# One software pipeline for the KV and the Q/gate projections of an encoder block

### What is the reference?

```python
h = rms_norm(x, norm_mix[l])
z = h @ w_in[l]
aq, ak, av, bq, bk, bv, ga, gb = split_cols(z)
...
aq = apply_rope(rms_norm(aq, q_norm_a[l]), ang_axial)
ak = apply_rope(rms_norm(ak, k_norm_a[l]), ang_axial)
oa = gqa_attention(aq, ak, av)              # 8 query heads, 2 KV heads
...
bq, bk = apply_rope(bq, ang_1d), apply_rope(bk, ang_1d)
ob = diff_attention(bq, bk, bv, lam)        # softmax(q1 k1) - lam * softmax(q2 k2), 4 heads
ob = rms_norm(ob, subln_b[l]) * (1.0 - lambda_init)
y = jax.nn.sigmoid(ga) * (oa @ w_proj_a[l]) + jax.nn.sigmoid(gb) * (ob @ w_proj_b[l])
x = x + y @ w_out[l]
h = rms_norm(x, norm_ffn[l])
x = x + (jax.nn.silu(h @ w_gate_ffn[l]) * (h @ w_up_ffn[l])) @ w_down_ffn[l]
return rms_norm(x, norm_final)
```

### What was edited?

The weights of Q and of the gates go into U2 (a buffer that attention fills later), and their loads are issued at the start, behind that of w_kv. The barrier between the phases and the second set of front-end buffers are gone: one pipeline of 80 tiles runs the KV functions for T < 64 and the Q/gate functions for T >= 64. The gate groups become a stage of their own (p1b_Bg), which is emitted behind the normalization's transposition and xnT copy (p1b_A2) and no longer ahead of it. The copy of the transposed Q moves from ACT to DVE.

```diff
--- before.py
+++ after.py
@@ -303,19 +303,24 @@
                             E.wait(sc, v)
 
         ALL = [PE, ACT, DVE, POOL, SP]
+        Wq = U2[:, 0:8192].rearrange("p (c n) -> p c n", c=8)
+        Wg = U2[:, 8192:24576].rearrange("p (c n) -> p c n", c=8)
+        B_Wq, B_Wg = mkbuf("Wq"), mkbuf("Wg")
 
         with ExitStack() as es1:
             F = phase_front(es1, "p1")
             Wkv = es1.enter_context(nc.sbuf_tensor("Wkv", [128, 8, 1280], BF16))
             B_Wkv = mkbuf("Wkv")
             emit_dma(POOL, B_Wkv.dsem, Wkv[:], wview(w_kv), writes=[B_Wkv])
+            emit_dma(POOL, B_Wq.dsem, Wq, wview(w_q), writes=[B_Wq])
+            emit_dma(POOL, B_Wg.dsem, Wg, wview(w_g), writes=[B_Wg])
             tabt = [es1.enter_context(nc.sbuf_tensor(f"tabt{i}", [128, 256], F32)) for i in range(NTAB)]
             B_tab = [mkbuf(f"tabt{i}") for i in range(NTAB)]
             t1 = es1.enter_context(nc.sbuf_tensor("t1", [128, 512], F32))
             t2 = es1.enter_context(nc.sbuf_tensor("t2", [128, 512], F32))
-            sqs = es1.enter_context(nc.sbuf_tensor("sqs", [128, 128], F32))
+            sqs = es1.enter_context(nc.sbuf_tensor("sqs", [128, 512], F32))
             kg = es1.enter_context(nc.sbuf_tensor("kg", [128, 128], F32))
-            hs = es1.enter_context(nc.sbuf_tensor("hs", [128, 8], F32))
+            hs = es1.enter_context(nc.sbuf_tensor("hs", [128, 24], F32))
             B_t = (Buf(), [Buf(), Buf()])
             B_kg, B_hs, B_sqs = Buf(), Buf(), Buf()
             kpost = [es1.enter_context(nc.sbuf_tensor(f"kpost{i}", [128, 640], BF16)) for i in range(2)]
@@ -389,30 +394,11 @@
                                      vst[s4][:, :, 130 + h * 128:130 + (h + 1) * 128]) for h in range(4)],
                                    reads=[B_vst[s4]], writes=[B_vscr[g4 % 2]])
 
-            pipeline(64, [load1, p1_A1, p1_C1, p1_B, p1_A2, p1_C2], [0, 2, 5, 4, 3, 6])
-            B_p1_all = ([F["B_junk"], B_t[0], B_kg, B_hs, B_sqs, B_Wkv] + B_t[1] + F["B_xt"] + F["B_st"] + F["B_xn"] + F["B_xnT"] + B_tab
-                        + B_kpost[0] + B_kpost[1] + B_kst + B_vst)
-        barrier(B_p1_all, ALL)
-
-        qT_all = U1
-        with ExitStack() as es1:
-            F = phase_front(es1, "p1b")
-            Wq = es1.enter_context(nc.sbuf_tensor("Wq", [128, 8, 1024], BF16))
-            Wg = es1.enter_context(nc.sbuf_tensor("Wg", [128, 8, 2048], BF16))
-            B_Wq, B_Wg = mkbuf("Wq"), mkbuf("Wg")
-            emit_dma(POOL, B_Wq.dsem, Wq[:], wview(w_q), writes=[B_Wq])
-            emit_dma(POOL, B_Wg.dsem, Wg[:], wview(w_g), writes=[B_Wg])
-            tabt = [es1.enter_context(nc.sbuf_tensor(f"tabq{i}", [128, 256], F32)) for i in range(NTAB)]
-            B_tab = [mkbuf(f"tabq{i}") for i in range(NTAB)]
-            t1 = es1.enter_context(nc.sbuf_tensor("q_t1", [128, 512], F32))
-            t2 = es1.enter_context(nc.sbuf_tensor("q_t2", [128, 512], F32))
-            sqs = es1.enter_context(nc.sbuf_tensor("q_sqs", [128, 512], F32))
+            qT_all = U1
             qg = es1.enter_context(nc.sbuf_tensor("qg", [128, 512], F32))
-            hs = es1.enter_context(nc.sbuf_tensor("q_hs", [128, 24], F32))
             ee = [es1.enter_context(nc.sbuf_tensor(f"ee{i}", [128, 512], F32)) for i in range(2)]
             B_ee = [Buf(), Buf()]
-            B_t = (Buf(), [Buf(), Buf()])
-            B_qg, B_hs, B_sqs = Buf(), Buf(), Buf()
+            B_qg = Buf()
             qpost = [es1.enter_context(nc.sbuf_tensor(f"qpost{i}", [128, 1024], BF16)) for i in range(2)]
             B_qpost = [[Buf(), Buf()] for _ in range(2)]
             gst = [es1.enter_context(nc.sbuf_tensor(f"gst{i}", [128, 2048], BF16)) for i in range(2)]
@@ -423,26 +409,36 @@
             Gs = [PS[1][:, 0:512], PS[3][:, 0:512]]
             B_Gs = [PSB[1][0], PSB[3][0]]
 
...
+            def load1b(T):
+                t = T - 64
+                emit_dma(SP, F["B_xt"][T % NXT].dsem, F["xt"][T % NXT][:], x_own.ap()[t * 128:(t + 1) * 128, :], writes=[F["B_xt"][T % NXT]])
+                emit_dma(SP, B_tab[T % NTAB].dsem, tabt[T % NTAB][:], tab_own.ap()[t * 128:(t + 1) * 128, :], writes=[B_tab[T % NTAB]])
+
...
+            def p1b_B(T):
+                t = T - 64
+                i = T % 2
+                xnT = F["xnT"][T % NXNT]
+                B_xnT = F["B_xnT"][T % NXNT]
                 Z, B_z = Zs[i], B_Zs[i]
                 fns = []
                 for c in range(8):
                     fns.append(lambda e, c=c: e.matmul(Z[:, 0:512], lhsT=xnT[:, c, :], rhs=Wq[:, c, 0:512], start=(c == 0), stop=(c == 7)))
                     fns.append(lambda e, c=c: e.matmul(Z[:, 512:1024], lhsT=xnT[:, c, :], rhs=Wq[:, c, 512:1024], start=(c == 0), stop=(c == 7)))
                 emit_group(PE, fns, reads=[B_xnT, B_Wq], writes=B_z)
+
+            def p1b_Bg(T):
+                t = T - 64
+                i = T % 2
+                xnT = F["xnT"][T % NXNT]
+                B_xnT = F["B_xnT"][T % NXNT]
                 for q in range(4):
                     G, B_g = Gs[q % 2], B_Gs[q % 2]
                     emit_group(PE, [(lambda e, c=c, q=q, G=G: e.matmul(G, lhsT=xnT[:, c, :], rhs=Wg[:, c, q * 512:(q + 1) * 512],
@@ -455,27 +451,33 @@
                          reads=[B_e], writes=[B_gst[i]])
                 emit_dma(SP, B_gst[i].dsem, g_scr.ap()[t * 128:(t + 1) * 128, :], gst[i][:], reads=[B_gst[i]], writes=[B_gscr])
 
...
-            def p1b_C2(t):
-                i = t % 2
+            def p1b_C2(T):
+                t = T - 64
+                i = T % 2
                 emit_group(PE, [(lambda e, b=b: e.transpose(pKT_ap[:, b * 128:(b + 1) * 128], qpost[i][:, b * 128:(b + 1) * 128], ident[:]))
                                 for b in range(8)], reads=B_qpost[i] + [B_c2], writes=[B_pKT])
-                emit(ACT, lambda e: e.activation(out=qT_all[:, :, t * 128:(t + 1) * 128], in_=pKT_ap.rearrange("p (b n) -> p b n", b=8), func=AF.Copy),
+                emit(DVE, lambda e: e.tensor_copy(qT_all[:, :, t * 128:(t + 1) * 128], pKT_ap.rearrange("p (b n) -> p b n", b=8)),
                      reads=[B_pKT], writes=[B_U1])
 
-            pipeline(16, [load1b, p1b_A1, p1b_C1, p1b_B, p1b_A2, p1b_C2], [0, 2, 5, 4, 3, 6])
-            B_p1b_all = ([F["B_junk"], B_t[0], B_qg, B_hs, B_sqs, B_Wq, B_Wg] + B_t[1] + F["B_xt"] + F["B_st"] + F["B_xn"] + F["B_xnT"] + B_tab
-                         + B_qpost[0] + B_qpost[1] + B_gst + B_ee)
-        barrier(B_p1b_all, ALL)
+            def both(f_kv, f_q):
+                return lambda T: (f_kv(T) if T < 64 else (f_q(T) if f_q is not None else None)) if (f_kv is not None or T >= 64) else None
+
+            pipeline(80, [both(load1, load1b), both(p1_A1, p1b_A1), both(p1_C1, p1b_C1), both(p1_B, p1b_B), both(p1_A2, p1b_A2),
+                          both(None, p1b_Bg), both(p1_C2, p1b_C2)], [0, 2, 5, 4, 3, 4, 6])
+            B_p1_all = ([F["B_junk"], B_t[0], B_kg, B_hs, B_sqs, B_Wkv, B_qg, B_Wq, B_Wg] + B_t[1] + F["B_xt"] + F["B_st"] + F["B_xn"] + F["B_xnT"] + B_tab
+                        + B_kpost[0] + B_kpost[1] + B_kst + B_vst + B_qpost[0] + B_qpost[1] + B_gst + B_ee)
+        barrier(B_p1_all, ALL)
         if debug:
             B_dbg = mkbuf("dbg")
```

More of the change, by code:

```diff
@@ L424, in build_program, with p1b_A1, p1b_A2 @@
             B_Gs = [PSB[1][0], PSB[3][0]]
[L426 to L436, removed]
-                i = t % 2
-                xnT = F["xnT"][t % NXNT]
-                B_xnT = F["B_xnT"][t % NXNT]
+            def load1b(T):
+                t = T - 64
+                emit_dma(SP, F["B_xt"][T % NXT].dsem, F["xt"][T % NXT][:], x_own.ap()[t * 128:(t + 1) * 128, :], writes=[F["B_xt"][T % NXT]])
+                emit_dma(SP, B_tab[T % NTAB].dsem, tabt[T % NTAB][:], tab_own.ap()[t * 128:(t + 1) * 128, :], writes=[B_tab[T % NTAB]])
+            def p1b_A1(T):
+                t = T - 64
+                rmsnorm_1(F, T, gmix_b)
+            def p1b_A2(T):
+                t = T - 64
+                rmsnorm_2(F, T, pT_ap, B_pT)
+            def p1b_B(T):
[3 more added lines that the diff above has]
+                B_xnT = F["B_xnT"][T % NXNT]
                 Z, B_z = Zs[i], B_Zs[i]
@@ L456, in p1b_B, with p1b_C1 @@
                 emit_dma(SP, B_gst[i].dsem, g_scr.ap()[t * 128:(t + 1) * 128, :], gst[i][:], reads=[B_gst[i]], writes=[B_gscr])
-            def p1b_C1(t):
-                i = t % 2
+            def p1b_C1(T):
+                t = T - 64
+                i = T % 2
                 Z, B_z = Zs[i], B_Zs[i]
-                tb_, B_tb_ = tabt[t % NTAB], B_tab[t % NTAB]
+                tb_, B_tb_ = tabt[T % NTAB], B_tab[T % NTAB]
                 rq = head_rs(Z[:, 0:512], 8, sqs, hs, [B_z[0]], B_sqs, B_hs)
```

### What does the profiler show before the change?

The page is one execution under the profiler, slowest core; times in us unless marked ns, Lnnn a source line. Parts: engine busy times, 40 slices in busy tenths (PEclk is TensorE's granted clock), DMA queues, the critical chain, the costliest instruction groups (busy, mean ns, idle before and its releaser), DMA issues.

```text
span 3976.5 us, 54366 instructions; the slowest of 8 cores (3958.8 to 3976.5 us)
## 1 busy us (share of the span) xinstructions
PE 3330.9 (84%) x15524; PEld 1197.5 (30%) x15744; DVE 1676.6 (42%) x2500; ACT 2642.4 (66%) x3438; POOL 27.6 (1%) x35
## 2 busy tenths in 40 slices
PE   4777737769999999999978888788888869689998
PEld 2444413322222222222222222222222214334443
DVE  3666624420101111111576666766666645311212
ACT  3666627769898999998877888778887752211111
POOL 0000000000000000000000000000000000000000
PEclk9999969989999999999999999999999979899999
DMA  5666662120000000000100100100000024475332
GB/s 124 145 122 130 137 123 72 66 106 1 1 1 1 1 1 1 1 1 1 43 1 1 43 1 1 43 1 1 1 1 1 1 66 147 119 114 88 93 54 80
DMA packets 125786, 192.06 MB, mean 48 GB/s; under 512 B 48448, under 2 KB 93632, under 8 KB 124096
## 3 DMA queue, kind: packets, MB, share of 16 engines
q1 hardware_dynamic: 92496, 146.63, 14.0%
q0 software_dynamic: 33008, 41.95, 6.7%
HBM read 184.32 MB, written 46.17 MB: 58 GB/s over the span
## 4 chain that ended last, share of the span: by engine, by line
PE 66%; DVE 13%; ACT 9%; issue 5%; DMA 5%; another core or an unknown queue 0%; DVEq 0%; ACTq 0%; SPq 0%; POOL 0%; POOLq 0%
PE ps L609 16%; PE ps L533 8%; PE ps L539 7%; PE ps L540 6%; PE ps L534 5%; PE ps L541 5%; PE ps L803 4%; PE ps L806 4%; DVE l_f L560 3%; ACT p_sb L616 2%; ACT p1junk L246 2%; DVE p1xn L252 2%; DMA p4x<-x_scr 2%; PE ps L704 1%; PE ps L729 1%
## 5 line engine op out<-in xcount | busy, mean ns | idle before, releaser
L616 ACT ACTIVATE p_sb<-ps 128x1024 bf16<-128x1024 f32 x2048 | 1985.7, 1063 | 347.9 <-PE ps L610 132.9
L609 PE MATMUL ps<-U,kTs 64*128 64x512 bf16 x2048 | 799.0, 390 | 176.6 <-ACT p_sb L616 122.8
L546 DVE TENSOR_TENSOR accL<-accL,p_sb 128x512 f32<-128x512 f32 x1008 | 697.9, 692 | 354.7 <-ACT p_sb L616 336.8
L610 PE MATMUL ps<-U,kTs 64*128 64x512 bf16 x2048 | 812.6, 397 | 0.0
L609 PEld LDWEIGHTS ps<-U,kTs 64*128 64x128 bf16 x2048 | 190.4, 93 | 1093.0 <-issue 1093.0
L533 PE MATMUL ps<-p_sb,Vs 128*65 128x512 bf16 x1024 | 424.2, 414 | 21.7 <-DVE o_f L555 17.6
L540 PE MATMUL ps<-p_sb,Vs 128*128 128x512 bf16 x1019 | 395.7, 388 | 17.3 <-PE ps L610 15.5
L534 PE MATMUL ps<-p_sb,Vs 128*65 128x512 bf16 x1024 | 397.9, 389 | 0.0
L541 PE MATMUL ps<-p_sb,ones_b 128*128 128x512 bf16 x1024 | 396.7, 387 | 0.3
L539 PE MATMUL ps<-p_sb,Vs 128*128 128x512 bf16 x926 | 368.7, 398 | 21.7 <-DVE l_f L559 21.4
L555 DVE COPY o_f<-ps 65x1024 f32<-65x1024 f32 x16 | 19.5, 1221 | 807.2 <-PE ps L534 807.2
(11 more groups left out here) (151 smaller groups left out, 3135.5 us busy)
## 6 DMA issues: line engine op xcount, KB each, us to landing
p1xt<-x_all SPq DMA_DIRECT2D x64, 512.0 KB, 7.6
kT_scr<-kst SPq DMA_DIRECT2D x80, 128.0 KB, 4.1
kTs<-kT_scr SPq DMA_DIRECT2D x5, 2048.0 KB, 8.9
Wgs<-w_gate POOLq DMA_DIRECT2D x10, 1024.0 KB, 8.4
Wus<-w_up POOLq DMA_DIRECT2D x10, 1024.0 KB, 12.8
tabt<-tab_all SPq DMA_DIRECT2D x64, 128.0 KB, 6.4
vB_scr<-vst SPq DMA_DIRECT2D x64, 128.0 KB, 7.2
p1bxt<-x_own SPq DMA_DIRECT2D x16, 512.0 KB, 4.7
```

The lines of the kernel that those rows point to most:

```text
L546: emit(DVE, lambda e: e.tensor_tensor(out=accL1[:], in0=accL1[:], in1=P[:, 0:512], op=ALU.add), reads=[B_p[g % NPB], B_acc], writes=[B_acc])
L609: lambda e: e.matmul(Sg[:, 0:512], lhsT=kTs[s][0:64, kt * 128:(kt + 1) * 128], rhs=q0, start=True, stop=True),
L610: lambda e: e.matmul(Sg[:, 512:1024], lhsT=kTs[s][64:128, kt * 128:(kt + 1) * 128], rhs=q1, start=True, stop=True),
L616: emit(ACT, lambda e: e.activation(out=p_sb[g % NPB][:], in_=Sg[:], func=AF.Exp, scale=0.125), reads=B_S[sl], writes=[B_p[g % NPB]])
```

### How fast was the old version?

| | |
|---|---|
| Timed runs | median 4223.19 us (3987.04 to 4379.47, 3 runs) |
| Profiled execution | 3977.51 us; span 3976.5 us on the slowest core, 3958.8 to 3976.5 us over the cores |
| Busy over the span | PE 84%, ACT 66%, DVE 42%, POOL 1% |
| Busy from 440 to 520 us (KV tiles, 80 us) | PE 58.00, DVE 50.60, ACT 49.46 us |
| Busy from 520 to 580 us (seam, 60 us) | PE 10.88, DVE 11.07, ACT 9.95 us |
| Busy from 620 to 720 us (Q/gate tiles, 100 us) | PE 77.29, DVE 43.14, ACT 71.69 us |
| Chain that ended last, over the span | PE 66%, DVE 13%, ACT 9%, issue 5%, DMA 5% |

### What was predicted before the run?

It took the kernel as bound by no one busy engine, but by weight waits between phases and PE and ACT taking turns. From 3987 us, 99 sooner less 8 for the stream left about 3896; predicted 3895, range 3860 to 4125.

### Faster or slower?

Run time went down by 2.8%.

| | before | after |
|---|---|---|
| Timed, median of 10 runs | 3986.5 us | 3872.45 us |
| Ratio | 1 | 0.9718, 95% interval 0.9705 to 0.9730 |
| Profiled execution, span of the slowest core | 3976.5 us | 3873.5 us |
| Issue of attention's V load, median of the 8 cores | 856.5 us | 750.8 us |

Four of the ten runs of each kernel took 2.8 to 10% longer than the rest, two of the three behind the median of 4223 us further up among them; the ratio and all times of the experiments leave such runs out.

What follows compares the result with a forecast made beforehand.

Steps and rivals of the forecast that it cites:

- the seam: Between KV and Q/gate phases: waiting for weights, last KV normalization 506.82 us, Wg landing until 591.45; the merge removes it.
- three KV steps: From last KV normalization to Q's first projection in the merged pipeline: steps of about 7.5 us, start near 529 us.
- ACT's work: Per merged Q/gate tile: statistics with DVE wait 4.5 us, copy 1.01, gates 8.15, together 13.7; ACT sets the step.
- The step before: Q/gate phase before the change: one tile takes 16.64 us, 796.59 to 813.23, as PE and ACT take turns.
- The weight stream at the start: During KV tile loads: 12.6 MB of weights stream beside them, for which 8 us of the gain is taken off.
- The case named for the other side: Stream starves KV loads about twice 49.57 us, Q/gate step stays 16.64: some 4050 us; chance of slower 0.04.
- attention's load: Behind both phases: issued near 758 us instead of 856.59, 99 us sooner, before 8 us off for the weight stream.
- tail: After the sixteen Q/gate steps of 219 us, before attention's load is issued: some 10 us.

### Why was the prediction right, and where its terms were off?

The main cause has two halves of similar weight: the seam between the KV and the Q/gate tiles is gone, 58 to 61 us, and the Q/gate tile is shorter, 45 to 48 us. Together they made the start of attention 105.7 us earlier, and that came through to the end (from there on the slowest core took 3119.9 us before and 3121.8 after):

| Part of the change | Attention starts earlier by | How it was measured |
|---|---|---|
| Gate groups emitted behind the next tile's xnT copy, qT copy on DVE | 45 to 48 us | both done alone in the two-phase kernel 47.5; only the order undone in the merged kernel, the copy left on DVE, 44.7 |
| of which the qT copy on DVE, given the new order | 14 us | put back on ACT alone in the merged kernel 13.8 |
| Weights of Q and gates loaded at the start | 33 us | done alone in the two-phase kernel 32.9 |
| Barrier, drain and refill taken out | 25 to 28 us | by difference, no run took out the barrier alone: 105.7 - 32.9 - 47.5 = 25.3, or with the old order in the merged kernel 856.5 - 795.5 - 32.9 = 28.1 |

The copy's 14 us hang on the order: with the gate groups ahead of the xnT copy again and the qT copy still on DVE, the mean step was 16.28 us, as it was before the change with that copy on ACT. Taking work off ACT paid only once ACT set the step.

- *The seam is removed.* The forecast let Q's first projection follow the last KV normalization by three KV steps. Right. PE's three waits between the last KV and the first gate matmul (18.5 us of drain and refill, 17.9 for Wq, 17.7 for Wg) became one of 1.2 us. The prediction read the seam mainly as a wait for weights. With only the weights loaded early the kernel took 0.9912 of the time before and PE still idled 20.1 us between the phases: drain and refill had lain ahead of the weights' waits, not only beside them.

- *The order of the stages sets the step of a Q/gate tile before the change, and ACT's work sets it after.* Right. The forecast summed ACT's work to 13.7 us; the step measured 13.46. With only the gate groups put back ahead of the xnT copy, PE idled 3.8 us in each tile again and the mean step was 16.28 us (3918.3 us for the whole kernel). With only the qT copy put back on ACT the step grew from 13.46 to 14.43 us. DVE does that copy in 0.69 us where ACT took 1.0, a price for which the prediction had no row. The Trainium skill, in "VectorE: DVE Perf Modes", section "Why PSUM operands drop a tier", lets DVE copies out of PSUM go at twice the base rate at best, and at the base rate for float32; the trace agrees, with 0.69 us for this 128x1024 bfloat16 copy beside 1.22 us for attention's 65x1024 float32 copy.

```profile
650.34 0.69 DVE L470 COPY U<-ps 128x1024 bf16<-128x1024 bf16 x1 [0.98 <-PE ps L468]
```

- *The step before was taken as 16.64 us.* This was one tile's length, not the mean of 16.28. Steps come in two lengths there, 16.65 and 14.95 us, by whether the projection's first matmuls run at the lower clock after PE's wait. The sum was not hurt by it, since it was built on the time at which attention starts.

- *The weight stream at the start costs 8 us.* Too much: with only the weights loaded early the 64 KV normalizations spanned 468.6 us in place of 466.4. The loads of x did become slower: the ten issued from 41 to 106 us took 15.5 us to land in the median after the change, 29.3 at most, and 3.7 and 9.4 before. But each is issued as soon as one of four buffers is free, three to four steps of 7.5 us ahead of its use, and ACT waited for them only 5.8 us in all. The case named for the other side, that the stream would starve the KV loads for some 100 us, had the slower loads right; the buffers hid nearly all of it.

- *Where the size fell short.* The forecast put attention's load at about 766 us, the cost of the stream included; it came at 751.67 us on the slowest core. The parts: 5 us too much for the stream (the last KV normalization came 3.3 us later, not 8); 3.5 us since the first Q projection started 18.9 us (510.13 to 529.05) behind the last KV normalization and not three whole KV steps, 22.4; some 4 us from 16 steps of 13.46 in place of 13.7; 3 us of tail (529.05 + 16 x 13.46 = 744.4, then 7.3 us and not 10). Together some 15 us, all on the same side. That Q's first projection came at 529.05 us, where the forecast had 529 without the stream, is luck: KV tiles that ended 3.3 us later and a way to Q that was 3.5 us shorter cancelled. So 3895 us was forecast and 3872.45 measured, a gain of 2.8% where the forecast had 2.3%. The rest of these 22.5 us, some 8, lies within the spread from run to run: the profiled executions differ by 103 us and the medians by 114, as the one before lay 9 us below its median of 3986.5 us and the one after 2 us above its own.

### What carries over to other kernels?

Where engines run in program order, look at what is emitted between a result and the copy that lets the next tile start: here twelve activations ahead of one copy of 1.0 us made PE wait 3.8 us in every tile, and moving one stage in a list was worth nearly half of the gain. Here the barrier between two pipelines cost PE 18.5 us of drain and refill and then what was left of the two loads asked for behind it, 17.9 and 17.7 us; buffers that a later phase fills can hold the next phase's weights until then. An engine relieved of work helps only where it sets the step: the qT copy's move was worth 14 us in the new order and showed no gain in the old one. And loads issued some tiles ahead can become several times slower at hardly any cost to the kernel. Before summing what a stage costs, take the mean over many tiles: one tile can be the long or the short kind.

### What did the runs show of the hardware beyond what was expected?

PE's granted clock was lower where it waited longer in each tile. Windows of the traces from 620 to 720 us (length, then for each engine busy time and count: PE, weight loads, DVE, ACT, POOL; then PEclk, DMA share, GB/s), before:

```profile
620.00:720.00 100.00, 77.29 (x386) 36.61 (x393) 43.14 (x78) 71.69 (x129) 0.00 (x0) 0.91 0.23 77
```

and after:

```profile
620.00:720.00 100.00, 86.63 (x481) 40.75 (x480) 58.01 (x104) 80.83 (x150) 0.00 (x0) 1.00 0.23 71
```

With one wait of some 3.8 us in each tile the mean granted clock was 0.91, and most tiles ran the first matmuls of their projection at 1.2 GHz (one every 0.43 us, not 0.21). After the change, with waits of 1.7 us and less in these tiles, it was 1.00; with the qT copy alone put back on ACT, PE waited up to 2.67 us in some tiles and it was 0.95. With only the gate groups put back ahead of the xnT copy, a wait of 3.76 us was followed by the full clock in one tile and one of 3.81 us by the lower clock in the next, so the wait alone does not tell which tile pays. Where it was paid it made the step 1.7 us longer.

The weight stream slowed the loads beside it, and the kernel hardly noticed. Windows from 40 to 80 us, before:

```profile
40.00:80.00 40.00, 30.03 (x172) 16.49 (x176) 20.45 (x49) 22.41 (x57) 0.00 (x0) 0.96 0.33 99
```

and after:

```profile
40.00:80.00 40.00, 27.60 (x157) 14.87 (x158) 18.32 (x45) 21.09 (x51) 0.00 (x0) 0.93 1.03 209
```

The share of busy DMA time went from 0.33 to 1.03 and the rate from 99 to 209 GB/s. The longest load of x in this stretch stands in the chain of waits after the change:

```profile
49.33 29.32 DMA p1xt<-x_all
```

Its buffer was free behind the normalization at 47.97 us; the tile that it brought was normalized at 80.79 us. From the first to the seventh normalization it took 39.56 us, and 37.44 before: 2 us lost.
